# Delta-rule heads: the transposed inverse by turning, GpSimd on whole tiles, and moved filling

### What is the reference?

```python
lower = jnp.where(strict, jnp.einsum("bhncd,bhnsd->bhncs", k_beta, k) * decay, 0.0)
eye = jnp.eye(CHUNK, dtype=f32)
t_inv = lax.linalg.triangular_solve(eye + lower, jnp.broadcast_to(eye, lower.shape),
                                    left_side=True, lower=True, unit_diagonal=True)
eg = jnp.exp(g)
u = jnp.einsum("bhncs,bhnse->bhnce", t_inv, v_beta)
w = jnp.einsum("bhncs,bhnsd->bhncd", t_inv, k_beta * eg[..., None])
qk = jnp.where(causal, jnp.einsum("bhncd,bhnsd->bhncs", q, k) * decay, 0.0)
...
def step(state, xs):
    q_c, qk_c, u_c, w_c, k_c, gl = xs
    v_new = u_c - jnp.einsum("bhcd,bhde->bhce", w_c, state)
    o = jnp.einsum("bhcd,bhde->bhce", q_c, state) + jnp.einsum("bhcs,bhse->bhce", qk_c, v_new)
    state = state * jnp.exp(gl)[..., None, None] + jnp.einsum("bhcd,bhce->bhde", k_c, v_new)
    return state, o
```

### Which lines change?

- Levels: `u_t` of a level is now got by turning `x_t` (four transposes) at the next level; only the last level still forms it by products.
- The pairs (`u_t`) are masked from `low_d` and then multiplied by the keys' rows; `x_t` of the pairs gets the identity added by VectorE straight from PSUM.
- GpSimd works on modulation tiles of all eight blocks; their loads are issued by the sync engine between the weight loads.
- Quarters are moved from `kb_rows` and `x_pairs` to `y0`, `v_new0` and `o_turn`; the order of VectorE's and ScalarE's other work in a head is moved, and two buffers go.

```diff
-DVE_STEPS = ["kss", "decay_arg", "g_left", "kb", "kb_decay", "lower", "u_pairs", "u0", "q_g", "qk"]
-ACT_STEPS = ["k_squares", "exp_decay", "exp_g", "exp_g_rows", "exp_last", "exp_left", "x_pairs", "q_squares"]
+DVE_STEPS = ["kss", "decay_arg", "g_left", "kb", "q_g", "kk_decay", "pair_decay", "u_pairs", "lower",
+             "x_pairs", "u0", "qk"]
+ACT_STEPS = ["k_squares", "exp_decay", "exp_g", "exp_g_rows", "exp_last", "exp_left", "q_squares"]
...
-    PE_STEPS += [f"y{_n}"] + _x + [f"u{_n}"]
+    PE_STEPS += [f"y{_n}"] + ([f"u{_n - 1}"] if _n else []) + _x
     ACT_STEPS += [f"u{_n}"]
-    DVE_STEPS += [f"y{_n}"] + (["kbeg_scale", "v_beta", "k_beg"] if _n == 0 else ["q_sum"] if _n == 1 else []) + _x
-    DVE_STEPS += ["k_dec"] if _n == 0 else []
-PE_STEPS += ["w"]
+    DVE_STEPS += [f"y{_n}"] + (["kbeg_scale", "v_beta"] if _n == 0 else ["q_sum"] if _n == 1 else []) + _x
+    DVE_STEPS += ["k_dec"] if _n == 0 else ["k_beg"] if _n == 3 else []
+PE_STEPS += [f"u{LEVELS - 1}", "w"]
...
-HEAD_FILL.update(kb_rows=2, x_pairs=3, o_turn=2)
-LAST_FILL = dict(HEAD_FILL, y1=2, y2=2, y3=2, y4=2, y5=2, v_new0=2, ada_turns=2)
+HEAD_FILL.update(y0=2, v_new0=2, o_turn=3)
+LAST_FILL = dict(HEAD_FILL, y1=2, y2=2, y3=2, y4=2, y5=2, v_new0=2, v_new1=2, v_new2=2, ada_turns=2)
...
-        ada_w = sb("ada_w", [P, 2, KD // 2, P], at=work + 2048 * len(names))
-        ada_s = sb("ada_s", [P, 6, P], at=work + 2048 * len(names) + 4096)
-        assert work + 2048 * len(names) + 4096 + 3072 <= end - 65536
+        ada_w = sb("ada_w", [P, 2, KD, P], at=work + 2048 * len(names))
...
-            with sp.Fori(0, H - 1) as i:
-                for t, c in enumerate((SCC0, Q0 + P, K0 + P, V0 + P, SCX0, SCB0, GA0, Z0 + P)):
-                    load(HEAD.tile(t, i), cols(w_in, i * P + c))
...
+            def ada_load(h, j, i, done):
+                sp.wait_ge(ada_own, 24 * i + 4 * done + 5)
+                sp.dma_start(ada_w[:, j % 2], ada_tile(h, j)).then_inc(ada_land[j % 2], 16)
+            for t in range(2):
+                head_tile(t, 0)
+            sp.wait_ge(ab_dve, AB_LINKS)
+            for j in range(2):
+                sp.dma_start(ada_w[:, j], ada_tile(0, j)).then_inc(ada_land[j], 16)
+            for t in range(2, 6):
+                head_tile(t, 0)
+            with sp.Fori(0, H - 2) as i:
+                head_tile(6, i)
+                head_tile(7, i)
+                ada_load(i, 2, i, 0)
+                ada_load(i, 3, i, 1)
+                head_tile(0, i + 1)
+                ada_load(i, 4, i, 2)
+                head_tile(1, i + 1)
+                ada_load(i, 5, i, 3)
+                ada_load(i + 1, 0, i, 4)
+                head_tile(2, i + 1)
+                ada_load(i + 1, 1, i, 5)
+                for t in (3, 4, 5):
+                    head_tile(t, i + 1)
...
-            def ada_load(h, j, half):
-                ks = slice(4 * half, 4 * half + 4)
-                src = w_ada[:, ks, bass.ds(h * (4 * P) + (2 * D + j * P), P)] if j < 4 else \
-                    w_ada_f[:, ks, bass.ds(h * (2 * P) + (j - 4) * P, P)]
-                nc.gpsimd.dma_start(ada_w[:, half], src).then_inc(ada_land[half], 16)
...
-                def modulation(j, half):
-                    w = ada_w[:, half]
-                    pool.wait_ge(ada_land[half], 96 * h + 16 * (j + 1))
-                    add(w, w, cact[:, 1, 4 * half:4 * half + 4].unsqueeze(2).to_broadcast([P, 4, P]), MULT)
+                def modulation(j):
+                    w = ada_w[:, j % 2]
+                    pool.wait_ge(ada_land[j % 2], 48 * h + 16 * (j // 2 + 1))
+                    add(w, w, cact[:, 1, :].unsqueeze(2).to_broadcast([P, KD, P]), MULT)
+                    add(w[:, 0:4], w[:, 0:4], w[:, 4:8])
                     add(w[:, 0:2], w[:, 0:2], w[:, 2:4])
-                    add(w[:, 0] if half else ada_s[:, j], w[:, 0], w[:, 1])
-                    if half:
-                        add(ada_s[:, j], ada_s[:, j], w[:, 0])
-                    if j < 5:
-                        ada_load(h, j + 1, half)
-                    elif more:
-                        ada_load(h + 1, 0, half)
-                modulation(0, 0)
+                    add(ada_s[:, j], w[:, 0], w[:, 1])
...
                     if n >= 1:
-                        modulation((n + 1) // 2, (n + 1) % 2)
-                for n in range(LEVELS + 1, 12):
-                    modulation(n // 2, n % 2)
+                        modulation(n - 1)
+                modulation(LEVELS - 1)
...
-                after_pe("x_pairs")
-                nc.scalar.activation(gd["x_t"][:], bank(4), ACT.Copy).then_inc(g_act, 1)
...
                 for n in range(LEVELS):
                     after_pe(f"u{n}")
                     nc.scalar.activation(gd["u_t"][:], bank(6), ACT.Copy).then_inc(g_act, 1)
-                    if more and n == 0:
-                        after_dve("q_g")
-                        conv_tap(stage, 1, i, 0, h + 1)
-                        ahead(1)
+                    if more and n in (0, 2, 4):
...
+                after_act("exp_g_rows")
+                nc.vector.tensor_tensor(gd["q_g"][:], gd["q_s"][:], gd["y_t"][:], MULT).then_inc(g_dve, 1)
                 after_act("exp_decay")
+                after_pe("kk_qk")
+                for n in range(NC):
+                    kk = nc.vector.scalar_tensor_tensor(part(gd["low_d"], n), part(bank(5), n), small[:, S_KN + n:S_KN + n + 1],
+                                                        part(gd["dec"], n), MULT, MULT)
+                kk.then_inc(g_dve, 1)
+                own("kk_decay")
+                nc.vector.tensor_tensor(chunks(gd["u_t"][:]), chunks(gd["low_d"][:]), every(cst[:, C_L1:C_L1 + P]), MULT)\
+                  .then_inc(g_dve, 1)
                 after_pe("kb_rows")
-                nc.vector.tensor_tensor(gd["low_d"][:], gd["dec"][:], bank(7), MULT).then_inc(g_dve, 1)
-                own("kb_decay")
-                for n in range(NC):
-                    low = nc.vector.scalar_tensor_tensor(part(gd["low"], n), part(bank(5), n), small[:, S_KN + n:S_KN + n + 1],
-                                                         part(gd["low_d"], n), MULT, MULT)
-                low.then_inc(g_dve, 1)
-                own("lower")
-                nc.vector.tensor_tensor(chunks(gd["u_t"][:]), chunks(gd["low"][:]), every(cst[:, C_L1:C_L1 + P]), MULT)\
-                  .then_inc(g_dve, 1)
+                own("pair_decay")
+                nc.vector.tensor_tensor(gd["u_t"][:], gd["u_t"][:], bank(7), MULT).then_inc(g_dve, 1)
+                nc.vector.tensor_tensor(gd["low"][:], gd["low_d"][:], bank(7), MULT).then_inc(g_dve, 1)
+                after_pe("x_pairs")
+                nc.vector.tensor_tensor(chunks(gd["x_t"][:]), chunks(bank(4)), every(ident), ADD).then_inc(g_dve, 1)
                 own("u_pairs")
                 nc.vector.tensor_tensor(chunks(gd["u_t"][:]), chunks(gd["u_t"][:]), every(ident), ADD).then_inc(g_dve, 1)
-                after_act("exp_g_rows")
-                nc.vector.tensor_tensor(gd["q_g"][:], gd["q_s"][:], gd["y_t"][:], MULT).then_inc(g_dve, 1)
                 for n in range(NC):
                     qk = nc.vector.scalar_tensor_tensor(part(gd["qk_t"], n), part(bank(6), n), small[:, S_KN + n:S_KN + n + 1],
...
-                if more:
-                    conv_silu(2, h + 1)
-                    short_conv()
...
                     if more and n == 0:
+                        short_in()
+                        short_tap(0)
+                    if more and n == 1:
+                        short_tap(2)
+                    if more and n == 2:
                         ahead(4)
+                    if more and n == 3:
+                        ahead(5)
...
-                after_dve("u0")
+                after_dve("u_pairs")
                 after_act("exp_last")
                 by_chunk(4, u_t, None, True).then_inc(g_pe, 1)
-                by_chunk(7, q_s, None, True).then_inc(g_pe, 1)
+                by_chunk(5, q_s, None, True).then_inc(g_pe, 1)
                 for n in range(LEVELS):
                     fill(f"y{n}")
                     pe.wait_ge(g_pool, step(POOL_STEPS, f"mask{n}", h))
                     if n:
                         after_dve(f"x{n - 1}")
                     else:
-                        after_act("x_pairs")
+                        after_dve("x_pairs")
                     by_chunk(4, low_part[n % 2], x_t).then_inc(g_pe, 1)
-                    fill(f"x{n}")
-                    if n == LEVELS - 1:
-                        fill(f"u{n}")
+                    if n:
+                        by_chunk(6, x_t, None, True).then_inc(g_pe, 1)
+                    fill(f"x{n}" if n < LEVELS - 1 else f"u{n}")
                     after_dve(f"y{n}")
-                    if n:
-                        after_act(f"u{n - 1}")
+                    after_act(f"u{n - 1}" if n else "q_squares")
                     if n < LEVELS - 1:
```

(163 more changed lines are left out.)

### Where does the old version spend its time?

The page is one execution under the profiler, slowest core; times in us unless marked ns, Lnnn a source line. Parts: engine busy times, 40 slices in busy tenths (PEclk is TensorE's granted clock), DMA queues, the critical chain, the costliest instruction groups (busy, mean ns, idle before and its releaser), DMA issues.

```text
span 2240.6 us, 30921 instructions
## 1 busy us (share of the span) xinstructions
PE 2170.1 (97%) x10664; PEld 1788.9 (80%) x10664; DVE 1329.0 (59%) x1870; ACT 861.5 (38%) x1360; POOL 544.4 (24%) x571
## 2 busy tenths in 40 slices
PE   5899999999999999999999999999899999999998
PEld 4788888888888878888888888888777777888886
DVE  6767766676735454344456656544688867565531
ACT  3332333233323223232224555432466645545322
POOL 0478777877760030000110000012000000000011
PEclk8999999999999999999999999999999999999999
DMA  7333333333333323333332333333211123333332
GB/s 281 95 109 103 94 102 99 103 103 102 99 99 104 122 76 106 101 94 92 93 96 78 111 96 94 96 92 93 66 56 49 53 78 93 94 94 101 89 97 71
DMA packets 352577, 216.97 MB, mean 97 GB/s; under 512 B 8648, under 2 KB 342914, under 8 KB 350979
## 3 DMA queue, kind: packets, MB, share of 16 engines
q1 hardware_dynamic: 344019, 188.47, 28.7%
q0 software_dynamic: 7968, 27.27, 4.1%
q10 hardware_dynamic: 528, 0.40, 0.1%
HBM read 211.92 MB, written 4.19 MB: 96 GB/s over the span
## 4 chain that ended last, share of the span: by engine, by line
PE 81%; DVE 9%; issue 4%; POOL 2%; ACT 2%; DMA 1%; SPq 1%; DVEq 0%; POOLq 0%; ACTq 0%
PE ps L2057 23%; PE ps L2059 23%; PE ps L2058 23%; PE ps L2230 5%; PE ps L2084 2%; DVE w_lo L1218 2%; POOL ada_w L642 1%; DMA ada<-w_ada 1%; DVE a_t_lo L1950 1%; ACT at_swap L1121 1%; DVE gd_u_t L1515 1%; DVE a_sb L1974 1%; DMA raw<-w_in 0%; PE ps L2526 0%; DVE small L1941 0%
## 5 line engine op out<-in xcount | busy, mean ns | idle before, releaser
L2057 PE MATMUL ps<-h_hi,w_hi 128*128 128x512 f32 x1896 | 769.3, 406 | 10.5 <-DVE h_lo L1282 5.5
L2059 PE MATMUL ps<-h_hi,w_lo 128*128 128x512 f32 x1896 | 742.5, 392 | 0.0
L2058 PE MATMUL ps<-h_lo,w_hi 128*128 128x512 f32 x1896 | 741.5, 391 | 0.0
L1218 DVE TENSOR_TENSOR w_lo<-raw,w_hi 128x1024 fp32r<-128x1024 f32 x336 | 449.2, 1338 | 364.7 <-ACT w_hi L735 364.2
L735 ACT ACTIVATE w_hi<-raw 128x1024 fp32r<-128x1024 f32 x336 | 355.4, 1058 | 629.3 <-PE ps L2059 594.7
L2057 PEld LDWEIGHTS ps<-h_hi,w_hi 128*128 128x128 f32 x1896 | 358.6, 189 | 82.2 <-issue 14.2
L2059 PEld LDWEIGHTS ps<-h_hi,w_lo 128*128 128x128 f32 x1896 | 357.4, 188 | 77.9
L2058 PEld LDWEIGHTS ps<-h_lo,w_hi 128*128 128x128 f32 x1896 | 358.9, 189 | 64.8
L2057 PE MATMUL ps<-act_hi,w_hi 128*128 128x512 f32 x528 | 208.6, 395 | 0.0
L2059 PE MATMUL ps<-act_hi,w_lo 128*128 128x512 f32 x528 | 207.0, 392 | 0.0
L2058 PE MATMUL ps<-act_lo,w_hi 128*128 128x512 f32 x528 | 204.9, 388 | 0.0
(11 more groups left out here) (358 smaller groups left out, 2863.0 us busy)
## 6 DMA issues: line engine op xcount, KB each, us to landing
raw<-ffn_w_up SPq DMA_DIRECT2D x88, 512.0 KB, 3.8
raw<-w_in SPq DMA_DIRECT2D x72, 512.0 KB, 3.8
raw<-w_ffn_in SPq DMA_DIRECT2D x44, 512.0 KB, 3.8
ada_w<-w_ada POOLq DMA_DIRECT2D x64, 256.0 KB, 3.4
raw<-ffn_w_down SPq DMA_DIRECT2D x32, 512.0 KB, 3.7
raw<-diff_w_qkv SPq DMA_DIRECT2D x24, 512.0 KB, 3.7
ada<-w_ada SPq DMA_DIRECT2D x8, 1024.0 KB, 13.2
ada_w<-w_ada_f POOLq DMA_DIRECT2D x32, 256.0 KB, 3.3
```

The lines of the kernel that those rows point to most:

```text
L1218: nc.vector.tensor_tensor(w_lo[:, tile.slot], raw[:, tile.raw], w_hi[:, tile.slot].bitcast(F32), SUB)\
L2057: nc.tensor.matmul(dst, w_hi[:, tile.slot, k], hi, start=first, stop=False)
L2058: nc.tensor.matmul(dst, w_hi[:, tile.slot, k], lo, start=False, stop=False)
L2059: return nc.tensor.matmul(dst, w_lo[:, tile.slot, k], hi, start=False, stop=last)
```

### How fast was the old version?

| | |
|---|---|
| time, median of three | 2242.24 us |
| the profiled execution | 2242.73 us, span 2240.6 us |
| PE busy | 2170.1 us, 97% |
| DVE, ACT, POOL busy | 1329.0 us, 861.5 us, 544.4 us |
| chain that ended last | PE 81%, DVE 9%, issue 4%, POOL 2%, ACT 2% |
| heads, 94 to 645 us of the span | PE 539.27, DVE 389.22, ACT 173.81, POOL 431.73 us busy of 551.00 |
| granted TensorE clock there | 1.00 |

### What was predicted before the run?

The prediction took TensorE to bound the kernel in the eight heads. From 2242.2 us it took 17 for removed TensorE work and 3 for pairs' waits, and added 2 for new waits: 2224 us, range 2214 to 2238.

### What happened to the run time?

The edit cost 1.1% of the run time.

The changed kernel took 2265.78 us (median of four, 2262.56 to 2267.44) against 2240.64 us for the kernel before (median of four, 2234.43 to 2243.74): ratio 1.0114, 95% interval 1.0088 to 1.014. It is slower by 25 us; 2224 us were forecast, with 2238 as the upper end.

The account below looks back on a forecast made before the run.

Parts of the forecast that it names:

- way to the other side: In each head, GpSimd's masks or weight loads queued behind its modulation come about 3 us late: 2248 us; slower, chance 0.07.
- 4.2 us to spare at the last mask: GpSimd's last mask in a head ends at 342.27 us, and TensorE opens the last level at 346.43.
- shorter levels and an earlier start: Of GpSimd's spare 4.2 us, faster levels take 2.3 us and the earlier start of the pairs about as much.
- should stay nearly the same: GpSimd's pace in the heads, without its own DMA issues but with sums over whole tiles, hardly changes.
- 0.5 us a head: Upper allowance for new waits because of GpSimd's pace, some 2 us in all, added to the forecast time.
- TensorE is the bound: In the eight delta-rule heads TensorE works almost without a gap; its longest sum of waits is 5.1 us.
- a level becomes 0.46 us shorter: Four transposes (0.35 us) replace a product group (0.81 us) at five levels a head: 18.4 us over 40 levels.
- The waits for the pairs: TensorE's waits for the pairs' tile, 5.1 us in all, of which 2 to 3 us were expected back.
- The 0.08 us a level: Possible extra cost of a transpose group behind products, leaving about 16 of the 18.4 us.
- The 16 to 18 us for the turned form: Transposes for products over 40 levels save 18.4 us, or about 16 with the transposes' extra cost; 17 entered the sum.
- as long as no helper falls behind: Condition in the heads under which TensorE work removed is what counts; GpSimd was named the helper to watch.
- The 3 us for the rest: Gain from forming the pairs ahead of the keys' rows: 2 to 3 of 5.1 us of waits; 3 in the sum.

### Why was the prediction wrong?

The kernel was slower by 25 us, where 2224 us, a gain, was forecast.

- **Main cause: modulation loads queued behind a weight tile.** In each of seven heads the sync engine sent the load of modulation tile 2 only after weight tile 7, which waits for a split of an earlier tile. In one head the buffer was free at 333.9 us and the load was sent at 341.8; GpSimd waited 4.85 us, the fifth level's mask came late, and TensorE waited, 35.5 us in all. With the loads of tiles 2 and 3 alone moved ahead of the weight tile, the changed kernel took 2241.5 us, 24.3 us less, although 14.9 us of waits then stood at the sixth level's mask. The prediction put nothing for this into its sum. As its way to the other side, at 7 in 100, it named late masks, or weight loads queued behind the modulation's; here it was the reverse, modulation loads behind a weight tile. It had looked at how long each engine works, not at when each load of the one in-order queue is allowed to go and what stands in front of it.
- **The entry was left out of the sum.** Ahead of the first head the queue waited for the decay columns before the third weight tile. ScalarE stood idle 7.3 us ahead of the split of that tile, the activation that frees TensorE's bank was behind it, and TensorE waited 10.9 us once, where the kernel before waited 3.4. With that tile moved ahead, alone, the kernel took 2259.9 us, 5.9 us less.
- **GpSimd's pace was mis-sized.** The prediction had 4.2 us to spare at the last mask, took about 4.6 of them off for shorter levels and an earlier start, held that the pace "should stay nearly the same", and allowed 0.5 us a head. With the loads in their places, GpSimd took 29.25 us from its second mask to the end of its last, where it had taken 26.8. TensorE then waited 2.1 us a head, 14.9 us in seven heads. With the last mask done before one modulation, same work, the kernel went from 2236.9 to 2213.9 us.
- **The clock was left out.** The prediction took all of a head at the full clock of the kernel before. In the changed kernel the granted clock was 1.00 before the wait, 0.50 (1.2 GHz in place of 2.4) after it, and back on its way up some 4 us later:

```profile
345.00:349.00 4.00, 3.13 (x18) 1.00 0.85 205
349.00:353.00 4.00, 0.00 (x0) 0.78 0.00 0
353.00:357.00 4.00, 3.92 (x15) 0.50 0.00 0
357.00:361.00 4.00, 4.00 (x23) 0.87 0.61 164
```

  (The stretch, its length, TensorE's busy time, then the granted clock.) A group of eight products took 2.07 us there in place of 1.05. The Trainium skill, TensorE: Matmul & The Clock Gate, section Part 1: The HAM clock gate, says that the clock is throttled by default and that activity releases it; the trace agrees, 0.50 behind the empty stretch. The mean clock of the whole execution was 0.978 against 0.990. So a late mask costs more than its wait. With the loads put right at both places, a head with the wait of 2.1 us took 70.6 us where the clock held and 72.2 where it fell; with the mask moved too it took 68.2. The wait thus cost 2.4 us in each of seven heads and the clock 1.6 more in five of them, 24.8 us by this estimate; the seven heads of the two traces differ by 24.9 us (502.3 and 477.4), and the whole time fell by 23.1.
- **What was right:** TensorE is the bound, and a level becomes 0.46 us shorter. Levels went from 5.44 to 4.98 us (333.03 to 338.01 after, 318.47 to 323.91 before). The waits for the pairs, 5.1 us, went too, where 2 to 3 were expected. The 0.08 us a level that the prediction took off for the transposes did not show (its 0.38 us over 40 levels are 15.2 us, not 16). The kernel before, in one head:

```profile
318.47 1.05 PE L2230 MATMUL ps<-gd_x_t,gd_low_d 128*128 128x128 f32 x8
...
323.91 1.05 PE L2230 MATMUL ps<-gd_x_t,gd_dia 128*128 128x128 f32 x8
```

- **The 16 to 18 us for the turned form were too much.** This form gets the transposed inverse by four transposes in place of four products. With no late loads and the last mask early, the turned form is worth 11.1 us (2224.9 with products, 2213.9 with turning). In one head it gave 1.65 us, not 2.3, since one level took 5.60 us where 4.98 is usual: about 0.2 us of that stand ahead of a product that waits for VectorE, 0.4 ahead of one that waits for GpSimd's mask. Put alone into the kernel before, it gave nothing (2242.8 against 2239.0 us), since there the convolution taps delayed VectorE's copy of the inverse: TensorE waited 14.0 us for it, against 1.4. "So what counts is TensorE work removed, as long as no helper falls behind": that no helper would fall behind was the failed step.
- **The 3 us for the rest were too little.** The kernel with products as before, all else of the change, the loads put right and the last mask early took 2224.9 us against 2238.3 for the kernel before, 13.4 us less. TensorE's listed waits over the heads fell from 12.6 to 5.6 us; where the other part comes from was not tried. So the repaired kernel (2213.9 us) lies 24.4 us below the kernel before, by the lower end of the forecast range, but its two parts are 11 and 13 us where 17 and 3 were forecast: that their sum (24 and 20) comes near is partly luck.

### What carries over to other kernels?

When loads of a second consumer move into a queue that issues in order, write down for each load when its buffer is free, what stands in front of it, and what that waits for; in this kernel 8 us of delay on a load beside the main stream cost 24 us in seven heads. When the bounding engine's step becomes shorter, compare the new step with each helper's whole period between two deliveries, not with its busy share: GpSimd was busy less than before and still came 2.1 us late. A helper's urgent small piece belongs ahead of its long piece that nobody waits for.

### What did the runs show of the hardware that was not expected?

- The clock fell behind waits of 2.1 us in one head and not in another of the same execution. With the modulation tiles' loads moved and the entry put right, the waits were 2.12 or 2.13 us in all seven heads; the granted clock fell in five of them (in one to 0.50 from 267 to 269 us, behind a wait that ended at 265.97) and stayed at 1.00 in two. What decides it was not tried.
- The same VectorE operation (`gd_q_s<-gd_th,gd_q_s`, 128x512, both inputs in SBUF) took 0.68 us in the changed kernel while GpSimd was idle for its load (342.42 us) and 2.08 us in the kernel with the mask moved (315.89 us), where it ran beside GpSimd's multiplication of 128x1024 (315.53 us, 1.90). The Trainium skill, GPSIMD Engine Reference, section 1. Specifications, says that GpSimd shares its SBUF interfaces with VectorE and contends with its instructions of two SBUF inputs; these two rows agree. In the kernel before, with multiplications of 128x512, the longest of the 24 VectorE operations of this form took 1.29 us. That larger GpSimd operations hold VectorE longer at a time fits these rows, but was not tried by itself.
